# One product of 512 columns for the weight's high part in the up projections of a two-block model

### What is the reference?

```python
def rmsnorm(x, g, eps=NORM_EPS):
    x32 = x.astype(jnp.float32)
    y = x32 * lax.rsqrt(jnp.mean(x32 * x32, axis=-1, keepdims=True) + eps)
    return (y * g.astype(jnp.float32)).astype(x.dtype)

def swiglu(h, w_up, w_down):
    gate, up = jnp.split(h @ w_up, 2, axis=-1)
    return (jax.nn.silu(gate) * up) @ w_down

# in layer i of two, with D_MODEL = 1024 and D_FF = 2816:
x = x + 0.5 * swiglu(rmsnorm(x, norm_g[i, 0]), ffn_w_up[i, 0], ffn_w_down[i, 0])
...
x = x + 0.5 * swiglu(rmsnorm(x, norm_g[i, 2]), ffn_w_up[i, 1], ffn_w_down[i, 1])
```

### What was edited?

The tokens' high and low parts become one tensor of two planes, so that one matmul can stream both under the same high weights: 512 columns into a whole bank. The product with the low weights goes to the first 256 columns of that bank. A half now has two banks (one of gate, one of value), and two halves take turns. ScalarE copies the second 256 columns of both banks to SBUF (`low_parts`, before the weight split of its step), VectorE adds them to the first columns and multiplies by the norm in a second instruction.

```diff
-    hTh = sb("hTh", [128, KT, T], F32R, stage_a)
-    hTl = sb("hTl", [128, KT, T], F32R, stage_a)
+    hT2 = sb("hT2", [128, 2, KT, T], F32R, stage_a)
+    hTh, hTl = hT2[:, 0], hT2[:, 1]
...
+    LOW = view(1024, 2, 2, T)
...
     def banks(name):
-        return 4 if name and name.startswith("up") else 2
+        return 2
+    def up_pair(e):
+        return PX[:, e % 2].rearrange("p (b h n) -> p b h n", b=2, h=2)
...
+                if name and name.startswith("up"):
+                    o = P[4 + 2 * e + b]
+                    mm(o.rearrange("p (h n) -> p h n", h=2), WH[:, u, c:c + 128], hT2[:, :, k], start=k == 0, stop=False,
+                       skip_group_check=True)
+                    last = mm(o[:, 0:T], WL[:, u, c:c + 128], xh[:, k], start=False, stop=k == KT - 1, skip_group_check=True)
+                    continue
...
+        def low_parts(U, E, s, j, parity):
+            act.wait_ge(S["half_used"], U + 1)
+            if j >= 2:
+                act.wait_ge(S["bank_free"], E - 1)
+            nc.scalar.activation(LOW[:, j % 2], up_pair(parity)[:, :, 1], copy).then_inc(S["low_ready"], 1)
...
         def gate_silu(E, s, j):
-            act.wait_ge(S["bank_free"], E + 1)
+            act.wait_ge(S["gup_ready"], s + 1)
...
                 for j in range(2, 6):
+                    low_parts(r * 4 + (U + j), r * 4 + (E + j), r * 4 + (s0 + j), j, E + j)
                     split_loop(U + j + 2, r, j)
...
             def normalised(u, e, s, j):
-                dve.wait_ge(S["half_used"], u + 1)
+                dve.wait_ge(S["low_ready"], s + 1)
...
-                tt(GUP[:, j % 2], P[4 + (E + j) % 4][:].rearrange("p (a b) -> p a b", a=2),
-                   rstd[:].unsqueeze(1).broadcast_to([128, 2, T]), ALU.mult).then_inc(S["bank_free"], 1)
+                tt(GUP[:, j % 2], up_pair(E + j)[:, :, 0], LOW[:, j % 2], ALU.add).then_inc(S["bank_free"], 1)
+                dve.wait_ge(S["bank_free"], e + 1)
+                tt(GUP[:, j % 2], GUP[:, j % 2], rstd[:].unsqueeze(1).broadcast_to([128, 2, T]), ALU.mult).then_inc(S["gup_ready"], 1)
```

More of the change, by code:

```diff
@@ L210, in program @@
         index_ready dots_ready gelu_ready coef_ready diag_ready v_used g2_diag g2_tr g2_ready gfin_landed
-        update_done sqs_ready rstd_made prod_ready rcol_tr rcol_ready m2_ready xf_ready fss_ready fstd_ready y_ready stored peer_free""".split()
+        update_done low_ready gup_ready sqs_ready rstd_made prod_ready rcol_tr rcol_ready m2_ready xf_ready fss_ready fstd_ready y_ready stored peer_free""".split()
     S = {n: sem(n) for n in names}
@@ L747, in statistics @@
                 mm(stat_bank(name)[:, 0:T], ones[:], NT[:, 0], start=True, stop=True).then_inc(S["ss_ready"], 1)
-            wide = banks(name) == 4
+            wide = name.startswith("up")
             cols_half(U, U % 2, E, E % banks(name), pieces=m, name=name)
@@ L761, in ffn @@
                 for j in range(2, 6):
-                    cols_half(r * 4 + (U + j), (U + j) % 2, r * 4 + (E + j), (E + j) % 4, name=f"up{i}{f}")
+                    cols_half(r * 4 + (U + j), (U + j) % 2, r * 4 + (E + j), (E + j) % 2, name=f"up{i}{f}")
             p = phases[f"down{i}{f}"]
@@ L1272, in step @@
             def step(j):
-                if j != 1:
+                if j == 0:
+                    split(U + 2)
+                    late_std(f"up{i}{f}")
+                low_parts(U + j, E + j, s0 + j, j, E + j)
+                if j == 0:
+                    split(U + 3)
+                if j >= 2:
                     split(U + j + 2)
-                if j == 0:
-                    late_std(f"up{i}{f}")
-                    split(U + 3)
                 gate_silu(E + j, s0 + j, j)
@@ L1782, in normalised @@
                     dve.wait_ge(S["prod_ready"], s - 1)
-                tt(GUP[:, j % 2], P[4 + (E + j) % 4][:].rearrange("p (a b) -> p a b", a=2),
-                   rstd[:].unsqueeze(1).broadcast_to([128, 2, T]), ALU.mult).then_inc(S["bank_free"], 1)
+                tt(GUP[:, j % 2], up_pair(E + j)[:, :, 0], LOW[:, j % 2], ALU.add).then_inc(S["bank_free"], 1)
+                dve.wait_ge(S["bank_free"], e + 1)
+                tt(GUP[:, j % 2], GUP[:, j % 2], rstd[:].unsqueeze(1).broadcast_to([128, 2, T]), ALU.mult).then_inc(S["gup_ready"], 1)
             def product(e, s, j):
-                dve.wait_ge(S["bank_free"], e + 1)
+                dve.wait_ge(S["gup_ready"], s + 1)
                 dve.wait_ge(S["sil_ready"], s + 1)
```

### What does the profiler show before the change?

The page is one execution under the profiler, slowest core; times in us unless marked ns, Lnnn a source line. Parts: engine busy times, 40 slices in busy tenths (PEclk is TensorE's granted clock), DMA queues, the critical chain, the costliest instruction groups (busy, mean ns, idle before and its releaser), DMA issues.

```text
span 2031.7 us, 29629 instructions
## 1 busy us (share of the span) xinstructions
PE 1779.2 (88%) x11398; PEld 1467.2 (72%) x11398; DVE 1354.5 (67%) x2183; ACT 776.7 (38%) x1252; POOL 914.9 (45%) x857
## 2 busy tenths in 40 slices
PE   7999999999999999989999789779788777777776
PEld 6999999999999999989999788666333332332222
DVE  5778855787377647667764576479899975544443
ACT  5444344544354435565443356332333231211111
POOL 5545620154016350111635012056777777777771
PEclk9999999999999999999999899889999899999999
DMA  7785644566467664346756244378999999999996
GB/s 232 228 289 187 198 155 166 177 211 217 164 188 230 211 207 139 122 140 193 231 207 203 88 149 148 104 278 323 409 409 409 409 409 409 410 409 409 410 410 259
DMA packets 248263, 515.46 MB, mean 254 GB/s; under 512 B 16049, under 2 KB 157666, under 8 KB 248162
## 3 DMA queue, kind: packets, MB, share of 16 engines
q0 software_dynamic: 83024, 301.01, 38.7%
q1 hardware_dynamic: 164466, 211.92, 31.4%
q10 hardware_dynamic: 672, 1.18, 0.2%
HBM read 508.81 MB, written 5.26 MB: 253 GB/s over the span
## 4 chain that ended last, share of the span: by engine, by line
PE 50%; DVE 17%; POOL 14%; issue 8%; DMA 6%; ACT 5%; ACTq 0%; DVEq 0%; SPq 0%; POOLq 0%
PE PX L646 8%; PE PX L648 8%; PE PX L647 8%; PE P L646 6%; PE P L648 6%; PE P L647 6%; POOL early_u L615 4%; POOL early_v L615 3%; DVE WL L1661 3%; POOL late_u L615 3%; POOL late_v L615 3%; ACT WH L1206 2%; PE P L1149 2%; DMA early_v<-in_peer_v,M 2%; DMA early_u<-in_peer_u,M 2%
## 5 line engine op out<-in xcount | busy, mean ns | idle before, releaser
L646 PE MATMUL PX<-hTh,WH 128*128 128x256 f32 x1600 | 461.4, 288 | 20.4 <-DVE WL L1661 15.1
L1661 DVE TENSOR_TENSOR WL<-WR,WH 128x2048 fp32r<-128x2048 f32 x134 | 320.9, 2395 | 216.9 <-ACT WH L1206 216.8
L647 PE MATMUL PX<-hTl,WH 128*128 128x256 f32 x1600 | 455.7, 285 | 0.0
L648 PE MATMUL PX<-hTh,WL 128*128 128x256 f32 x1600 | 455.4, 285 | 0.0
L1206 ACT ACTIVATE WH<-WR 128x2048 fp32r<-128x2048 f32 x134 | 255.8, 1910 | 354.8 <-PE P L648 224.0
L646 PEld LDWEIGHTS PX<-hTh,WH 128*128 128x128 f32 x1600 | 310.2, 194 | 26.9 <-DVE WL L1661 16.4
L1149 PE MATMUL P<-early_v,M 128*128 128x512 f32 x544 | 258.4, 631 | 80.9 <-DMA early_v<-in_peer_v,M 69.2
L647 PEld LDWEIGHTS PX<-hTl,WH 128*128 128x128 f32 x1600 | 310.3, 194 | 0.8 <-issue 0.7
L648 PEld LDWEIGHTS PX<-hTh,WL 128*128 128x128 f32 x1600 | 310.0, 194 | 0.0
L1149 PE MATMUL P<-late_v,M 128*128 128x512 f32 x480 | 229.1, 634 | 78.9 <-DMA late_v<-in_peer_v,M 60.8
L646 PE MATMUL P<-actH,WH 128*128 128x256 f32 x992 | 284.6, 287 | 2.8 <-DVE WL L1661 1.8
(11 more groups left out here) (329 smaller groups left out, 3147.0 us busy)
## 6 DMA issues: line engine op xcount, KB each, us to landing
WR<-in_ffn_w_up SPq DMA_DIRECT2D x88, 1024.0 KB, 7.6
WR<-in_ffn_w_down SPq DMA_DIRECT2D x44, 1024.0 KB, 6.6
adaW<-in_w_ada POOLq DMA_DIRECT2D x48, 512.0 KB, 4.9
WR<-in_diff_w_in SPq DMA_DIRECT2D x14, 1024.0 KB, 6.5
WR<-in_w_in SPq DMA_DIRECT2D x13, 1024.0 KB, 7.3
WR<-in_mem_w_kv SPq DMA_DIRECT2D x8, 1024.0 KB, 6.6
WR<-in_peer_wq SPq DMA_DIRECT2D x8, 1024.0 KB, 8.2
WR<-in_pool_w_in SPq DMA_DIRECT2D x6, 1024.0 KB, 6.4
```

What stands on the lines that cost most here:

```text
L646: mm(o, wh, xh, start=first, stop=False, skip_group_check=skip)
L647: mm(o, wh, xl, start=False, stop=False, skip_group_check=skip)
L648: return mm(o, wl, xh, start=False, stop=last, skip_group_check=skip)
L1661: tt(split_view(WL, U % 2, kind), raw(c % 2, kind, h), split_view(WH, U % 2, kind).bitcast(F32), ALU.subtract)\
```

### What were the times without the change?

| what | value |
|---|---|
| median of 3 runs | 2035.44 us (2034.89 to 2036.11) |
| the profiled execution, its own time | 2032.95 us |
| its span in the profile | 2031.7 us |
| granted TensorE clock, mean | 0.964 |
| TensorE matmul, busy | 1779.2 us (88%), 11398 instructions |
| VectorE, busy | 1354.5 us (67%) |
| ScalarE, busy | 776.7 us (38%) |
| GpSimd, busy | 914.9 us (45%) |

### Did it help?

Change in run time: +2.0%.

The change made the kernel slower: 2076.12 us in median (2064.09 to 2091.31), beside 2035.27 us for the kernel before on the same chips. The ratio is 1.0197, with a 95% interval of 1.0169 to 1.0224, so some 41 us. The profiled execution has 2077.32 us, its span 2076.1 us, 44.4 us more than before.

What follows compares the result with a forecast made beforehand. TensorE's floor would fall to 5.55 us a half, but a late chain through ScalarE and VectorE would make halves 6.1 us in mean, 0.2 more than now: 88 x 0.2 = 17 us slower, 2051 us, range 2021 to 2076.

Steps and rivals of the forecast that it cites:

- TensorE saves 13 ns for each product left out: Up projections: 32 products replace 48 in each half, saving 0.21 us a half, 18 us in all, if nothing else holds it.
- The path to the weights: Up projections: the chain from ScalarE's copy through VectorE to the weights' low part, some 6.3 us where TensorE offers 5.55.
- 5.4 to 5.6: VectorE's pure work in us for one half of an up projection after the change, right at TensorE's new floor of 5.55.
- TensorE sets the pace, with VectorE close behind: Up projections before the change: TensorE's 48 products take 5.76 us of a 5.92 us half, VectorE works 4.67 us.
- The direction: Whole kernel: slower by over 0.2%, given chance 0.64; faster by over 0.2% had 0.26, within 0.2% had 0.10.
- the stated range: Whole kernel's time after the change: 2021 to 2076 us around the predicted 2051 us.

### Why was the prediction wrong in size and right in direction?

Forecast were 2051 us, 17 more than before (which would make 2052); measured were 2076, 41 more. The main cause of the measured 41 us: the copy on ScalarE and the second VectorE instruction lengthen the path from the end of a half to the weights of the next but one, and where GpSimd's instructions stretch VectorE's, this path outlasts TensorE's half. Put into the old kernel alone, with its products untouched, this work cost some 35 us. With GpSimd's three large instructions left out on both sides, the whole change cost 8 us (2036.85 against 2028.79), so some 33 of the 41 us need the two together.

Point by point, by what was forecast:

- *TensorE saves 13 ns for each product left out, 18 us in all.* Twice too much. It took the 13 ns above the columns' time for a fixed price of a product. But the 512-column product takes 0.24 us, twice the 0.12 of 256, so what stands above the columns' time grows with the columns. Three products of 0.36 became a pair of 0.354: 0.10 us a half, 9 us at most.
- *The path to the weights is some 6.3 us against a half of 5.55, late in every second half or so, 0.2 us a half in mean, 17 us.* The mechanism was right, the size was not. This is the term that failed: the up projections took 0.48 us more for each half, not 0.2. It was worked out from mean durations, and a mean is neither of the two cases. VectorE's instructions were even shorter in the mean than forecast, 4.89 us a step (from 600 to 700 us) in place of 5.4 to 5.6. But an undisturbed step, from copy to low part, took 5.30 us and cost nothing, and one beside GpSimd took 8.26 us and made TensorE wait 2.59. The waits were fewer than every second half and longer: 27 in 88 halves, 1.1 us in mean and 3.2 at most, so that TensorE's wait for the weights' low parts, in the loop over the halves, rose from 1.8 to 30.5 us in the profiles.
- *Nothing was put down for the clock.* Behind that wait of 2.59 us the granted clock stood at 0.50 (1.2 GHz) and a pair took 0.64 us in place of 0.354. In the second up projection the clock is 0.93 in mean over 155 us, about 11 us lost there; before it was 1.00. In the other three it is within 0.01 of the kernel before: the second has the longest waits for the loop's low parts, three of 2.59 us or more, where the others have 2.2 us at most. The Trainium skill (TensorE: Matmul & The Clock Gate, What's actually happening) says that the gate follows how busy TensorE has been; the trace agrees, with 1.00 before the wait and 0.50 behind it. The change's executions spread over 27 us and those before over 8; the change's shortest, 2064 us, has a mean clock of 0.960 and its longest, 2091 us, one of 0.941. That this comes from how often the clock falls was not tested.
- *Nothing was put down for the banks.* With two pairs of banks in place of four single ones, the third half of each projection needs the first one's pair back, and that addition stands behind the norm's square root and reciprocal: 9.7 us in four waits, three of them 3.1 us. With the first copy and addition moved ahead of the norm the wait was 1.0 us, and the median 8 us lower.
- *TensorE sets the pace, with VectorE close behind.* In the kernel before that holds: TensorE waited 1.8 us in all for the loop's low parts. After the change it holds no longer where GpSimd is at work. With the weights' low part moved to the front of VectorE's step (and the wait for the banks gone) the kernel took 2046.60 us, and in the stretch looked at VectorE worked without a pause, 12.15 us for two halves that TensorE could do in 11.3. With the copy and the addition left out the time was 2041.52 against 2033.8 us; the wait for the banks, 9.7 us, is still in it, so the shorter half was worth little at best.

The sum in the profiles: 28.7 us more of the wait for the low parts, 9.7 for the banks, 11 or more by the clock, less 9 of the product, about 40; the spans differ by 44.4. The parts overlap, so this sum is a reading, not a measurement of each.

The direction was forecast for the right reason, the longer path. That the time came out at the very end of the stated range is luck: neither the clock nor the banks were in the sum, and the saving on TensorE was in it at twice its size.

### What carries over to other kernels?

Where a stage repeats under a limit of one period, price the path for each kind of step, not by its mean: a step that is long only beside another engine's work costs in full, and the short ones give nothing back. Before paying VectorE or ScalarE time for TensorE time, look at the longest steps of the engine that would pay, and at what the reduced number of buffers makes the first round wait for.

### What did the runs show of the hardware?

- A product of 512 columns in fp32r costs twice one of 256 at 2.4 GHz (0.24 and 0.12 us from start to start). At 1.2 GHz they took 0.43 and 0.21 us.
- VectorE's instructions that read one operand from PSUM kept their length beside GpSimd (the addition: 676 to 695 ns in all 88), while those with both operands in SBUF were stretched from 0.42 to 2.12 us (the activation's low part) and from 0.69 to 2.37 us (the scaling). The Trainium skill (SBUF — State Buffer, Who interferes with whom) says that a VectorE instruction with two SBUF inputs contends with a GpSimd instruction that reads SBUF, and that one with at most one, outside the two-port performance modes, does not. The trace agrees, with those numbers, and without GpSimd's large instructions the scaling took 698 ns in mean, in place of 820.
- A wait of 2.59 us in a dense stream of products had 1.2 GHz behind it (granted clock 0.50, a pair 0.64 us in place of 0.354); one of 3.1 us in the last up projection had not (granted clock 1.00 throughout).
